# Gate projections moved into the epilogue, SiLU computed as tanh, in a hybrid SSD and attention layer

**Profile.** The page is one execution under the profiler, slowest core; times in us unless marked ns, Lnnn a source line. Parts: engine busy times, 40 slices in busy tenths (PEclk is TensorE's granted clock), DMA queues, the critical chain, the costliest instruction groups (busy, mean ns, idle before and its releaser), DMA issues.

```text
span 4478.7 us, 77548 instructions; the slowest of 8 cores (4463.4 to 4478.7 us)
## 1 busy us (share of the span) xinstructions
PE 2990.4 (67%) x30597; PEld 2085.8 (47%) x30597; DVE 1454.4 (32%) x3027; ACT 1627.0 (36%) x3745; POOL 351.8 (8%) x430
## 2 busy tenths in 40 slices
PE   3666667666666666666666666666666666666665
PEld 2555555555555555554343434343434444443433
DVE  2332222333333333333232323233332323232323
ACT  3443333333333333333333333333333333333333
POOL 0111111100000000000000000000000000000000
PEclk9888888888888888888898988898988888988888
DMA  3440000011111111101101010101010101011010
GB/s 116 121 124 25 25 20 25 23 38 38 40 40 40 40 40 40 40 35 44 37 32 37 31 37 32 37 28 41 27 42 26 40 26 36 32 33 36 32 37 28
DMA packets 52774, 181.38 MB, mean 40 GB/s; under 512 B 5824, under 2 KB 6848, under 8 KB 52288
## 3 DMA queue, kind: packets, MB, share of 16 engines
q1 hardware_dynamic: 52416, 176.41, 12.1%
HBM read 130.25 MB, written 46.14 MB: 39 GB/s over the span
## 4 chain that ended last, share of the span: by engine, by line
PE 52%; ACT 20%; DVE 12%; issue 10%; DMA 3%; POOL 2%; DVEq 0%; SPq 0%; ACTq 0%; POOLq 0%
PE PA L204 20%; PE PB L204 18%; PE OC L204 7%; ACT Lt L212 5%; PE PT L208 4%; ACT xbcT L212 3%; ACT jk L212 3%; DMA xf<-x 3%; DVE XX L216 3%; ACT pT L212 2%; DVE Lt L216 2%; ACT L212 2%; ACT hbf L212 2%; POOL sm L216 2%; DVE y L216 2%
## 5 line engine op out<-in xcount | busy, mean ns | idle before, releaser
L204 PE MATMUL OC<-cb 128*128 128x256 bf16 x4665 | 864.4, 302 | 0.0
L204 PE MATMUL PB<-hT,w_sb 128*128 128x128 bf16 x6080 | 408.9, 230 | 137.5 <-DVE sm L216 74.9
L204 PEld LDWEIGHTS OC<-cb 128*128 128x128 bf16 x4665 | 427.2, 107 | 117.8 <-issue 34.1
L204 PEld LDWEIGHTS PB<-hT,w_sb 128*128 128x128 bf16 x6080 | 382.9, 104 | 157.9 <-issue 155.8
L216 DVE TENSOR_TENSOR Lt<-Lt,CBm 128x512 bf16<-128x512 bf16 x256 | 177.3, 693 | 697.3 <-ACT Lt L212 697.2
L216 POOL TENSOR_TENSOR sm<-sm,cf 128x1 f32<-128x1 f32 x193 | 138.8, 719 | 3277.2 <-DVE sm L220 2291.8
L212 ACT ACT_TABLE_LOAD x193 | 247.6, 1283 | 400.3 <-PE PB L204 370.8
L216 DVE TENSOR_TENSOR XX<-PT,sm 128x1024 bf16<-128x1024 bf16 x160 | 189.8, 1219 | 430.5 <-PE OC L204 321.9
L208 PE MATMUL PT<-cb,xbcT 128*128 128x128 bf16 x960 | 96.0, 237 | 307.7 <-DVE XX L216 256.4
L204 PE MATMUL PA<-xpad,dconv 128*128 128x128 bf16 x2220 | 160.9, 231 | 159.8 <-ACT xbcT L212 98.7
L212 ACT ACTIVATE Lt<-PB,sm 128x128 bf16<-128x128 f32 x512 | 147.0, 370 | 249.4 <-PE PB L204 205.0
(11 more groups left out here) (144 smaller groups left out, 4700.9 us busy)
## 6 DMA issues: line engine op xcount, KB each, us to landing
xf<-x SPq DMA_DIRECT2D x97, 512.0 KB, 4.0
ybwd<-y SPq DMA_DIRECT2D x32, 512.0 KB, 2.6
t<-ybwd SPq DMA_DIRECT2D x32, 512.0 KB, 4.1
t<-x SPq DMA_DIRECT2D x32, 512.0 KB, 3.6
out<-y SPq DMA_DIRECT2D x32, 512.0 KB, 3.0
xbcs<-xbcT SPq DMA_DIRECT2D x32, 384.0 KB, 2.6
xbcT<-xbcs SPq DMA_DIRECT2D x32, 384.0 KB, 3.2
y<-w_in SPq DMA_DIRECT2D x9, 512.0 KB, 5.4
```

The lines of the kernel that those rows point to most:

```text
L204: S.op("pe", lambda e: e.matmul(outap, lhsT, rhs, start=start, stop=True, skip_group_check=True), reads=[buf(r) for r in reads], writes=[b ...
```

**Starting point.**

- time, median of 2 runs: 4478.98 us (4477.85 to 4480.1)
- profiled execution: its own time: 4479.77 us
- profiled execution: span: 4478.7 us (cores 4463.4 to 4478.7)
- PE busy: 2990.4 us (67%)
- PE weight load busy: 2085.8 us (47%)
- DVE busy: 1454.4 us (32%)
- ACT busy: 1627.0 us (36%)
- table loads on ACT: 193, 247.6 us in all
- chain that ended last: PE 52%, ACT 20%, DVE 12%, issue 10%, DMA 3%
- forward tile: period of the output projection: 75.5 us (2961.01 to 3036.47)

**Task.**

```python
h = rms_norm(x, norm_in_g)
proj = einsum('bsd,de->bse', h, w_in)
z, xbc, dt_raw, q, k, v, ga = split(proj, PROJ_SPLITS)      # 1024, 1536, 32, 1024, 256, 256, 1024
xs, Bm, Cm = split(silu(conv5(xbc) + conv_b))
dt = softplus(dt_raw + dt_bias)
y = ssd_chunked(xs, dt_f, A_f, Bm, Cm) + reversed ssd_chunked(...) + d_skip * xs    # 16 heads of 64
y_ssd = rms_norm(y * silu(z), ssd_norm_g)                   # in two groups of 512
o = windowed_gqa(q, k, v, rel_bias, sink)                   # 16 heads of 64, window 128
y_attn = rms_norm(o * silu(ga), attn_norm_g)
out = rms_norm(x + concat(y_ssd, y_attn) @ w_out, final_norm_g)
```

**Modification.**

`proj_zg` of the next tile runs in the epilogue, second in the turn of the generators, and writes zs and gas of the other parity; the second pair of buffers lies in xpad, which the forward pass doesn't use otherwise. SiLU(v) is computed as u (1 + tanh(u)) with u = v/2: the weights of z and gate carry a factor 0.5 (their casts are then all on DVE), ACT computes the tanh out of PSUM, and DVE adds one and multiplies by PSUM. The stage between tiles is dropped; the first step of the SSD goes into the main stage.

```diff
+    zsb = [(zs[:], "zs"), (xpad[0][:].rearrange("p a b -> p (a b)")[:, 0:D], "xpad0")]
+    gasb = [(gas[:], "gas"), (xpad[1][:].rearrange("p a b -> p (a b)")[:, 0:D], "xpad1")]
...
+        iszg = (c0 + w <= TM_V)
         kq[0] += 1
-        e = "dve" if (isq or kq[0] % 2) else "act"
-        scale_cast(e, w_sb[:, kc, c0:c0 + w], st[:, 0:w], C_GIN + kc, 0.125 if isq else 1.0, [sn], [wname(c0)])
+        e = "dve" if (isq or iszg or kq[0] % 2) else "act"
+        extra = 0.125 if isq else (0.5 if iszg else 1.0)
+        scale_cast(e, w_sb[:, kc, c0:c0 + w], st[:, 0:w], C_GIN + kc, extra, [sn], [wname(c0)])
...
-        tt("dve", o1[:], o1[:], gas[:], ALU.mult, ["o1", "gas"], ["o1"])
+        tt("dve", o1[:], o1[:], gasb[i % 2][0], ALU.mult, ["o1", gasb[i % 2][1]], ["o1"])
...
-    def proj_zg(slot):
+    def proj_zg(slot, par):
         hs = "hT%d" % slot
-        for (col0, dst, dname) in ((TM_Z, zs, "zs"), (TM_GA, gas, "gas")):
+        for (col0, (dst, dname)) in ((TM_Z, zsb[par]), (TM_GA, gasb[par])):
             for hf in range(2):
                 bn = nextbank()
                 for kc in range(8):
                     mm(P[bn][:], hT[slot][:, kc, :], w_sb[:, kc, col0 + hf * 512:col0 + (hf + 1) * 512], kc == 0,
                        ["w_fwd", hs], bn)
-                act(dst[:, hf * 512:(hf + 1) * 512], P[bn][:], AF.Silu, [bn], [dname])
+                dv = dst[:, hf * 512:(hf + 1) * 512]
+                act(dv, P[bn][:], AF.Tanh, [bn], [dname])
+                S.op("dve", lambda g_, dv=dv, bn=bn: g_.scalar_tensor_tensor(
+                    out=dv, in0=dv, scalar=1.0, in1=P[bn][:], op0=ALU.add, op1=ALU.mult),
+                    reads=[buf(dname), bk(bn)], writes=[buf(dname)])
                 yield
...
-        tt("dve", y1[:], y1[:], zs[:], ALU.mult, ["y1", "zs"], ["y1"])
+        tt("dve", y1[:], y1[:], zsb[i % 2][0], ALU.mult, ["y1", zsb[i % 2][1]], ["y1"])
...
-    g_ssd = ssd_fwd_main(0)
     for i in range(NTH):
         slot = i % 2
-        gens = [g_ssd, attention(i, i > 0)]
+        gens = [ssd_fwd_main(i), attention(i, i > 0)]
...
         gens = [epi_chain(i)]
+        if i + 1 < NTH:
+            gens.append(proj_zg(1 - slot, (i + 1) % 2))
         if i + 2 <= NTH:
             gens.append(front_kv(i + 2, slot))
         if i + 1 < NTH:
             gens.append(dt_and_decay(1 - slot, 0, False))
             gens.append(proj_q(1 - slot))
         _run(gens)
-        if i + 1 < NTH:
-            g_ssd = ssd_fwd_main(i + 1)
-            _run([proj_zg(1 - slot), one_step(g_ssd)])
```

More of the change, by code:

```diff
@@ L551, in attention, with attn_epi @@
                 yield
-    def attn_epi():
+    def attn_epi(i):
         obanks = ["OA", "OB", "OC"]
@@ L617, in epi_chain @@
     def epi_chain(i):
-        gens = [ssd_epi(i), attn_epi()]
+        gens = [ssd_epi(i), attn_epi(i)]
         while gens:
@@ L694, in _build @@
     _run([front_kvonly(1, 1), dt_and_decay(0, 0, False), proj_q(0)])
-    _run([proj_zg(0)])
+    _run([proj_zg(0, 0)])
     def one_step(g):
```

**Forecast.** PE was taken to set the end of a forward tile (about 75.2 us), by its work and waits on DVE and ACT. -8.0 - 1.3 + 6.6 - 0.5 = -3.2 us a tile, 31 times: -99 us, so 4380 us, range 4280 to 4490.

**After the run.** New time over old: 1.047, so slower.

The changed kernel takes 4687.19 us (median of 11 runs, 4683.62 to 4750.26) against 4479.5 us for the kernel before in the same runs (median of 10). The ratio is 1.047 with a 95% interval of 1.0437 to 1.0503: slower by about 208 us, where 99 us less had been forecast. In some executions of every kernel here the cores of one die are granted a lower clock and end later; medians are over all executions, ratios leave the clearly disturbed ones out.

A forecast was written before the change was run, and what follows sets the result against it.

The forecast's parts named there:

- The stage between tiles saves 8.0 us: Between forward tiles: of PE's 14.9 us for z to gate matmuls, about 6.9 us remain waiting for XX; 8.0 us go.
- The epilogue grows by 6.6 us: Forward epilogue: moved z and gate projections make the transposes start 6.6 us later, through exposed matmuls and waits.
- 4.1 us of exposed matmuls: Epilogue on PE: of 7.6 us of z and gate matmuls, 3.5 us hide in idle time and 4.1 us do not.
- 2.5 us of bank and ACT waits: Epilogue: banks held through tanh and DVE operation, table loads and tanhs ahead of catbf on ACT; about 2.5 us exposed.
- the way to the other side: Epilogue: bank rotation serializes z, q and gate, PE stays at low clock; growth 12 us, about 4548 us; no separate chance.
- The table load in front of attention saves 1.3 us: Ahead of the first attention exponential: the 1.28 us load leaves the path; a tile's two loads are assumed in the epilogue.
- The main stage keeps its time but for the table load: Forward main stage: no term in the sum except 1.3 us a tile saved by the table load; otherwise implicitly unchanged.
- A denser epilogue gives 0.5 us of clock back: Output projection: first half takes 5.36 us against 3.8 us at full clock; a denser epilogue may return 0.5 us.
- The tanh form costs little: z and gate read-outs: no separate term; 0.60 us tanh and a DVE operation per projection counted only through epilogue waits.

**Why the prediction was wrong.**

The forecast was 4380 us; measured were 4687 us. It took a sum of -8.0 (stage between tiles) - 1.3 (table load) + 6.6 (epilogue) - 0.5 (clock) = -3.2 us a tile; the profiles show +6.7. Of the 9.9 us between them, 4.1 us lie in the epilogue, 5.2 us in the main stage (where only the 1.3 us of the table load were expected to change, and 3.9 us were lost), and 0.6 us in the output projection. The period itself was put at 75.2 us; one tile read in the trace gives 75.5 us, the mean is 75.25 us, and no term hangs on it.

**Main cause.** The z and gate read-outs (the tanh on ACT and the operation on DVE that empty a bank) were put into the middle of the epilogue's dependent chain, in shared banks and in program order. The stretch from `y1 + t2` to the transposes of catbf grew from 12.20 to 22.91 us a tile, 10.71 us, or 332 us over 31 tiles; the dropped stage gave back 250 us. With the same matmuls at the same place, but banks of their own and the read-outs behind the last scaling of catbf, this stretch was 13.47 us and the whole kernel took 4459.65 us, 227 us less. Of that, about 98 us came with other banks alone (4588.74 us).

**The stage between tiles saves 8.0 us: right.** Measured 8.06 us. What it had covered was left out of the account, see the main stage below.

**The epilogue grows by 6.6 us: the step that failed.** It was built from 4.1 us of exposed matmuls and 2.5 us of bank and ACT waits. The waits were seen but mis-sized, and the matmuls were the wrong cost. With all of them in place but late read-outs the epilogue grew by only 1.3 us, and the stretch behind it by 1.0 us. (With seven eighths of the z and gate matmuls left out the kernel still took 4682.92 us, but there the other matmuls ran slower, so that run is no proof by itself.) What the sum missed is that one late read-out stops three engines in turn. The tanh of the second z half starts 3.6 us after its matmuls (2298.9 to 2302.53); the second Q group waits 4.36 us for its bank and runs in 3.53 us instead of 1.95 us; its read-out and that of the first gate group hold back the scale of o and the dt chain on DVE, ACT waits for that chain, and in that tile the last scaling of catbf starts 11.6 us after the square sum of o instead of 2.6. The prediction named this very chain, with 12 us, as the way to the other side, at 4548 us. That was close for the epilogue, and the time still came out 139 us higher, for the main stage was missing there too. It should have been the likely case: the order of each engine could be written down from the program.

**The table load in front of attention saves 1.3 us: right in place, nothing in the balance.** The loads stayed two a tile (193 and 192 in all). The one ahead of attention is gone: in the tiles read, the first attention exponential starts 1.7 us after the bias matmul instead of 2.7 us. But a load before the logarithm now stands on the epilogue's chain: with the tanh form alone, the projections in their old stage, the way from `y1 + t2` to the square of y grew from 5.18 to 6.46 us. The prediction counted the gain on its own and the cost only within the 2.5 us of waits. No load stands between a tanh and the exponentials that follow it. The Trainium skill (ScalarE: Activation LUTs, on table sets) puts both into one set, and the trace agrees: with 31 tiles of tanhs the number of loads did not grow.

**The main stage keeps its time but for the table load: not said, but assumed, and wrong.** This is the second step that failed, a term put at nothing without a reason. The stage grew by 3.94 us. The load of x is issued on SyncE at the end of the tile, behind the store of the result, which waits for the tile's last operation. While the stage between tiles existed, its 15 us covered that load; without it ACT waits for it at the start of the main stage (1.27 us in the tile read), and PE behind ACT. With that load issued ahead of the epilogue and nothing else changed, the kernel took 4620.97 us instead of 4687.19, and the main stage 35.90 us instead of 38.65. The 1.2 us that remain over before are not explained by a run. In the tile read the stage now starts at half the clock (bias matmul 0.63 us), where before the z and gate matmuls ran up to it and it took 0.38 us.

**A denser epilogue gives 0.5 us of clock back: wrong.** The output projection took 9.10 us, 8.96 before. Waits of 4.36 us in the epilogue and 5.75 us behind the output projection are followed by matmuls at half the clock (3.53 us for 1.95, 0.63 for 0.38).

**The tanh form costs little: not in the sum.** Alone, with the projections in their old stage, it took 4581.32 us, 1.0195 of before. 1.3 us a tile is the table load. Most of the rest goes with the clock: one of the eight cores took 4501.2 us at a clock of 0.847, the others 4564.5 to 4579.2 at 0.821 to 0.827. What decides between the two stays open, and the move with SiLU kept was not run. So the 208 us are not cleanly split into a part of the form and a part of the move. What is shown is that with form and move both kept, the place and banks of the read-outs are worth 227 us.

With both losses mended at once (own banks and late read-outs, early load of x) the four executions took 4371.1, 4372.18, 4441.23 and 4493.35 us, the lower two about 2.4% under the kernel before; no interval can be given. The period was 71.68 us, 3.6 us under before. The gain that was forecast was there to be had, but not in this order of the work. That these times come near the forecast of 4380 us does not bear it out: they belong to another kernel, and its terms are not those of the sum.

**What to carry to other kernels.**

Moving independent work into the gaps of a dependent chain pays only if its read-outs also lie outside the chain: write down the order of each engine and of each bank, and see what stands behind every new operation. Issue matmuls early into banks that are free, and read them out where the other engines wait for nothing; behind the chain is better than within it, though even there the read-outs cost 1.0 us a tile among the copies of the transposes. When a stage is dropped, ask which transfers it covered: a load that was never in a wait can become one.

**What the hardware showed beside this.**

- Less PE work did not mean less time. With seven eighths of two projections left out, the granted clock of the forward half fell from 0.84 to 0.75, the first Q group took 3.57 us instead of 1.95 us, and the time changed by 4 us.
- One program on eight cores (the tanh form, projections in their old stage) settled into two rhythms in the same run: a period of 78.65 us at a clock of 0.827 on one core, 75.14 us at 0.847 on another, which changed over after ten tiles. With late read-outs the same tanh form ran at 0.844 to 0.848 on one die and 0.825 to 0.831 on the other.
